# Rotation by position in pairs of heads, with the projection groups beside it divided differently

### What does this kernel compute?

```python
def _even_mixer(h, w_in, ret_norm_g, hg_norm_g, lb, w_out):
    rq, rk, rv, rg, gq, gf, gi, gg = _split_cols(h @ w_in, EV_SIZES)
    rq = _rotary(_split_heads(rq, RET_HEADS), pos)
    rk = _rotary(_split_heads(rk, RET_HEADS), pos) * (RET_DK ** -0.5)
    ret = _retention_chunkwise(rq, rk, _split_heads(rv, RET_HEADS))
    ret = _merge_heads(_head_layer_norm(ret, ret_norm_g)) * silu(rg)
    hg = _hgrn2_chunkwise(gq, gf, gi, lb)           # heads split
    hg = _merge_heads(_head_rms_norm(hg, hg_norm_g)) * silu(gg)
    return jnp.concatenate([ret, hg], axis=-1) @ w_out

def cd_mixer(...):                                   # in the second block
    q_l = axial_rope(q_l.reshape(B, T, GLA_HEADS, GLA_DK)) * GLA_DK ** -0.5
    k_l = axial_rope(k_l.reshape(B, T, GLA_HEADS, GLA_DK))
    la_l = log_decay(a_l, dec_w, dec_b)              # cumulative sums follow
    ...
```

### Which lines change?

VectorE takes two neighbouring tiles per operation: bank pair times sin, tile pair times cos, sum, each of 128x1024, with the tables read twice through a stride of zero. TensorE still multiplies tile by tile, but raises its semaphore after the second of a pair. A pair of banks is free again when the pair's sum is done. With six banks that is three pairs; with the two banks of the `cd` mixer it is one. There is one buffer for all pairs, so each pair's first operation waits for the last sum. In the even mixer the lane's spans become (17, 19.5) for the rotation and (19.5, 21.5) for the retention. The `cd` mixer's spans stay.

```diff
-def rotary(k, name, tiles, table, bufs, banks=tuple(range(8))):
+def rotary(k, name, x, table, bufs, banks):
...
-    def mm(pe, g, bank):
-        return pe.matmul(bank, rot, tiles[g], start=True, stop=True)
-
-    def evac(who, dve, g, bank, link):
-        x, b = tiles[g], bufs[:, g % 2, :]
-        link(dve.tensor_tensor(b, bank, sin, ALU.mult))
-        link(dve.tensor_tensor(x, x, cos, ALU.mult))
-        return dve.tensor_tensor(x, x, b, ALU.add)
-
-    pipeline(k, name, len(tiles), mm, evac, 0, owner=lambda g: "dve", banks=banks)
+    both = lambda t: ap(t, 0, [[0, 2], [1, SEQ]])
+    tiles = [(y, g) for y in x for g in range(y.shape[1])]
+    pairs, nb = len(tiles) // 2, len(banks) // 2
+    s_turned, s_chain, s_rotated = stage_sems(k, name, "pe:mm_done", "dve:dve_chain", "dve:dve_freed")
...
+    @block.tensor
+    def _(pe):
+        k.share("pe", 0.5 / len(tiles))
+        k.join(pe, "pe", "dve", "act", "pool")
+        for n in range(pairs):
+            for i in range(2):
+                y, g = tiles[2 * n + i]
+                k.share("pe", (2 * n + i) / len(tiles))
+                if n >= nb and i == 0:
+                    pe.wait_ge(*s_rotated(n - nb + 1))
+                ins = pe.matmul(k.ps[:, first_bank(n) + i, :], rot, y[:, g], start=True, stop=True)
+            ins.then_inc(*s_turned.up(1))
+
+    @block.vector
+    def _(dve):
+        link = Chain(dve, s_chain)
+        for n in range(pairs):
+            y, g = tiles[2 * n]
+            y = y[:, g:g + 2]
+            k.share("dve", 2 * n / len(tiles))
+            dve.wait_ge(*s_turned(n + 1))
+            if n:
+                dve.wait_ge(*s_rotated(n))
+            link(dve.tensor_tensor(bufs, k.ps[:, first_bank(n):first_bank(n) + 2, :], both(sin), ALU.mult))
+            link(dve.tensor_tensor(y, y, both(cos), ALU.mult))
+            dve.tensor_tensor(y, y, bufs, ALU.add).then_inc(*s_rotated.up(1))
...
-    lane.span = (17, 18.5)
-    rotary(k, "ret_rot", [rq[:, h] for h in range(n)] + [rk[:, h] for h in range(n)], rope, tmp, banks=six)
-    lane.span = (18.5, 20.5)
+    lane.span = (17, 19.5)
+    rotary(k, "ret_rot", (rq, rk), rope, tmp, six)
+    lane.span = (19.5, 21.5)
     retention_core(k, rq, rk, rv, decay, scs, rq)
...
-    rotary(k, "cd_rot", [qk[:, m, 0:SEQ] for m in range(4)], rope, tmp[:, 0:2 * SEQ].rearrange("p (a b) -> p a b", a=2),
-           banks=(0, 1))
+    rotary(k, "cd_rot", (qk[:, :, 0:SEQ],), rope, tmp[:, 0:2 * SEQ].rearrange("p (a b) -> p a b", a=2), (0, 1))
```

More of the change, by code:

```diff
@@ L2850, in bias_rows, with _ @@
         k.bank_free[b] = s_copied(1)
-def rotary(k, name, tiles, table, bufs, banks=tuple(range(8))):
+def rotary(k, name, x, table, bufs, banks):
     cos, sin, rot = table[:, 0:SEQ], table[:, SEQ:2 * SEQ], table[:, 2 * SEQ:2 * SEQ + P]
-    def mm(pe, g, bank):
-        return pe.matmul(bank, rot, tiles[g], start=True, stop=True)
-    def evac(who, dve, g, bank, link):
-        x, b = tiles[g], bufs[:, g % 2, :]
-        link(dve.tensor_tensor(b, bank, sin, ALU.mult))
-        link(dve.tensor_tensor(x, x, cos, ALU.mult))
-        return dve.tensor_tensor(x, x, b, ALU.add)
-    pipeline(k, name, len(tiles), mm, evac, 0, owner=lambda g: "dve", banks=banks)
+    both = lambda t: ap(t, 0, [[0, 2], [1, SEQ]])
+    tiles = [(y, g) for y in x for g in range(y.shape[1])]
+    pairs, nb = len(tiles) // 2, len(banks) // 2
+    s_turned, s_chain, s_rotated = stage_sems(k, name, "pe:mm_done", "dve:dve_chain", "dve:dve_freed")
+    block = k.block
+    first_bank = lambda n: banks[2 * (n % nb)]
+    assert all(banks[2 * i + 1] == banks[2 * i] + 1 for i in range(nb))
+    @block.tensor
[23 more added lines that the diff above has]
+            dve.tensor_tensor(y, y, bufs, ALU.add).then_inc(*s_rotated.up(1))
+    @block.scalar
+    def _(act):
+        for g in range(len(tiles)):
+            k.share("act", g / len(tiles))
+    for n in range(pairs):
+        for i in range(2):
+            k.bank_free[first_bank(n) + i] = s_rotated(n + 1)
```

### What does the profiler show before the change?

The page is one execution under the profiler, slowest core; times in us unless marked ns, Lnnn a source line. Parts: engine busy times, 40 slices in busy tenths (PEclk is TensorE's granted clock), DMA queues, the critical chain, the costliest instruction groups (busy, mean ns, idle before and its releaser), DMA issues. The chain is left out here.

```text
span 3286.5 us, 41324 instructions
## 1 busy us (share of the span) xinstructions
PE 3172.8 (97%) x17152; PEld 2626.3 (80%) x17152; DVE 1696.4 (52%) x2448; ACT 1203.8 (37%) x1840; POOL 1.2 (0%) x6
## 2 busy tenths in 40 slices
PE   8989999999999999999999998999999999899999
PEld 7867878888877787888887866799998777578887
DVE  5756546554434564555433347577763545442334
ACT  4315443222325444322234236453332433342222
POOL 0000000000000000000000000000000000000000
PEclk9999999999999999999999999999999999999999
DMA  4222326773231131677422400423325442033332
GB/s 152 65 68 86 124 65 180 183 182 110 92 117 65 39 116 65 176 182 181 129 90 71 110 13 1 126 77 115 104 91 183 146 131 79 10 110 100 97 115 77
DMA packets 427594, 346.87 MB, mean 106 GB/s; under 512 B 24072, under 2 KB 362568, under 8 KB 427152
## 3 DMA queue, kind: packets, MB, share of 16 engines
q1 hardware_dynamic: 411312, 334.96, 34.1%
q10 hardware_dynamic: 16096, 9.26, 1.2%
HBM read 333.39 MB, written 10.80 MB: 105 GB/s over the span
## 5 line engine op out<-in xcount | busy, mean ns | idle before, releaser
L379 DVE TENSOR_TENSOR w_lo<-raw,w_hi 128x1024 fp32r<-128x1024 f32 (+1 forms) x452 | 520.8, 1194 | 704.9 <-ACT w_hi L366 704.5
L366 ACT CAST w_hi<-raw 128x1024 fp32r<-128x1024 f32 (+1 forms) x452 | 441.5, 1027 | 960.5 <-PE ps L422 689.9
L420 PE MATMUL ps<-slots,w_hi 128*128 128x512 f32 (+1 forms) x1680 | 660.0, 393 | 9.9 <-DVE slots L2023 9.9
L422 PE MATMUL ps<-slots,w_lo 128*128 128x512 f32 (+1 forms) x1680 | 642.0, 382 | 0.0
L421 PE MATMUL ps<-slots,w_hi 128*128 128x512 f32 (+1 forms) x1680 | 641.6, 382 | 0.0
L420 PEld LDWEIGHTS ps<-slots,w_hi 128*128 128x128 f32 x1680 | 316.9, 189 | 81.1 <-issue 11.2
L421 PEld LDWEIGHTS ps<-slots,w_hi 128*128 128x128 f32 x1680 | 316.9, 189 | 64.0 <-issue 6.2
L422 PEld LDWEIGHTS ps<-slots,w_lo 128*128 128x128 f32 x1680 | 316.5, 188 | 61.9
L420 PE MATMUL ps<-hT_hi,w_hi 128*128 128x384 f32 (+3 forms) x592 | 207.1, 350 | 2.5 <-ACT arena L1130 1.8
L420 PE MATMUL ps<-w_hi,hT_hi 128*128 128x512 f32 x504 | 202.0, 401 | 6.9 <-DVE hT_lo L1811 4.5
L421 PE MATMUL ps<-hT_lo,w_hi 128*128 128x384 f32 (+3 forms) x592 | 201.9, 341 | 0.0
(11 more groups left out here) (440 smaller groups left out, 4965.1 us busy)
## 6 DMA issues: line engine op xcount, KB each, us to landing
scratch_sb<-in_ada_w SPq DMA_DIRECT2D x96, 512.0 KB, 6.3
raw<-in_ffn_w_in SPq DMA_DIRECT2D x88, 512.0 KB, 7.3
raw<-in_ffn_w_down SPq DMA_DIRECT2D x30, 1024.0 KB, 5.1
raw<-in_ffn_w_gate SPq DMA_DIRECT2D x44, 512.0 KB, 4.0
raw<-in_ffn_w_up SPq DMA_DIRECT2D x44, 512.0 KB, 5.2
raw<-in_ffn_w_out SPq DMA_DIRECT2D x20, 1024.0 KB, 5.1
raw<-in_xa_w_kv SPq DMA_DIRECT2D x16, 1024.0 KB, 5.4
raw<-in_ev_w_in SPq DMA_DIRECT2D x15, 1024.0 KB, 5.4
```

The costliest lines, as they stand in the source:

```text
L366: act.copy(self.split_chunk(c)[0][:, half], self.raw_chunk(c)[:, half]).then_inc(self.split_hi, 1)
L379: ins = dve.tensor_tensor(lo[:, half], self.raw_chunk(c)[:, half], hi[:, half].bitcast(F32), ALU.subtract)
L420: pe.matmul(out, w[0], x[0], start=first, stop=False, skip_group_check=more)
L422: return pe.matmul(out, w[1], x[0], start=False, stop=last, skip_group_check=more)
```

### What were the times without the change?

| | |
|---|---|
| device time, median of 3 runs | 3292.48 us (3289.79 to 3294.0) |
| time of the profiled execution, and its span | 3288.34 us, 3286.5 us |
| TensorE busy | 3172.8 us, 97% |
| VectorE busy | 1696.4 us, 52% |
| ScalarE busy | 1203.8 us, 37% |
| mean granted TensorE clock | 0.991 |
| rotation, VectorE's operations | 36 of 128x512, in two places (192.8 to 212.8 us, 2733.5 to 2744.5 us) |

### What was predicted before the run?

TensorE was taken to bound the kernel nearly everywhere. Even mixer +1.2, second rotation +1.3 and +4.9, clock +6.6 us made 14.0 us: 3302.3 us profiled, 3306 us as median, range 3296 to 3311.

### Faster or slower?

Run time stayed within half a per cent, up by 0.34%.

| | before | after |
|---|---|---|
| device time, median | 3291.25 us (20 runs, 3288.52 to 3298.75 and one of 8191.39) | 3302.11 us (20 runs, 3296.46 to 3312.4) |
| profiled execution, its span | 3288.34 us, 3286.5 us | 3312.4 us, 3310.5 us |
| mean granted TensorE clock | 0.991 | 0.987 |

The changed kernel is slower: ratio 1.0034, 95% interval 1.0028 to 1.0041, or 11.2 us (9.2 to 13.5). The forecast was 3306 us, with a range from 3296 to 3311. The profiled execution of after is the longest of its 20 runs, so its places are read one by one and its total isn't.

The account below looks back on a forecast made before the run.

Parts of the forecast that it names:

- First rotation: Even mixer: first score +1.4 us later, after a wait of 1.3 instead of 5.8 us; clock staying up returns -2.0 us.
- Retention: Even mixer's scores: third score waits for a decay behind split, cast and the first head's copy, +3.4 us.
- Norms: Even mixer, ahead of the out-projection: 5.5 us moved away, 3.8 us come back as a wait, -1.6 us.
- Second rotation: cd mixer: third tile waits for the first pair, +1.3 us; TensorE's chunk waits for the split behind four sums, +4.9 us.
- the second place, not the first, makes the loss: The cd mixer's rotation, not the even mixer, was to make 8.8 us of the 14 us loss.
- The clock: Half speed behind new waits of 3.4, 3.8 and 4.9 us: 1.7, 2.3 and 2.6 us, together +6.6 us.
- The rival of the late split that hurts nobody: cd mixer: TensorE's wait for the late split would be met; kernel not slower, 3292 to 3299 us, chance 0.14.
- The rival of the cheap pair: Both rotations: VectorE does two elements per cycle, 2.2 us a pair; 3302 us, chance 0.01.
- The rival in which the clock stays up: New waits come but clock stays up: sum 7.4 us, 3300 us; up in two or three waits, chance 0.22.
- The clock's loss in the retention: Even mixer, behind the 3.4 us wait in the scores: half speed was to cost 1.7 us.

Follow-up runs that it names:

- the one with both edits: Changed kernel with VectorE's split ahead of the four sums in the cd mixer and ScalarE's cast ahead of the first copy in the retention: 3290.15 us, ratio 1.0002.

### Why was the prediction right, point by point?

- **First rotation, +1.4 us and -2.0 us.** Measured +1.1 after a wait of 1.12 us, and the clock stayed at 1.00. From the first score to the product with v the changed even mixer takes 8.55 us, the old order 10.90 and 10.73 in two traces: 2.3 us come back, where the sum had 2.0. Both terms have the right sign and nearly the right size; a pair takes 3.75 us instead of 3.78.
- **Retention, +3.4 us.** The wait came at the third score, by the chain of copy, cast and split that was foretold, and is 2.92 us: the term was half a microsecond too large. Putting the cast first removes it.
- **Norms, -1.6 us.** The out-projection starts 29.55 us behind the first matmul instead of 31.05, after a wait of 3.76 us: -1.5. The shorter lane in the retention removes the wait.
- **Second rotation, +1.3 and +4.9 us.** Measured 1.10 and 4.67 us. With the clock the stretch is 8.5 us longer, where the sum had 8.8 (1.3 + 4.9 + 2.6). That "the second place, not the first, makes the loss" is shown by the two kernels that change one place each. Putting the split first takes 192.0 - 185.2 = 6.8 us away, the wait of 4.7 and 2.1 that are put down to the clock. Of the 1.7 us that the pairs still cost there, 1.1 is the wait at the third tile; the rest is within the spread of the rows.
- **The clock, +6.6 us.** In the even mixer the terms without the new falls of the clock come to 1.1 - 2.3 + 2.9 - 1.5 = 0.2 us as measured (1.2 in the sum). The stretch is 3.7 us longer, so these falls took about 3.4 us there (4.0 in the sum). In the `cd` mixer it took 8.5 - 1.1 - 4.7 = 2.7 us (2.6). Together 6.1 instead of 6.6: right as a mean, but not as a rule for one execution. Of the three executions with this even mixer the longest stretch is 4.0 us above the shortest. Of these 4.0 us, 2.8 lie between the wait in the scores and the norms: 0.50 was granted behind that wait in the changed kernel and 1.00 in the kernel with the split first. The other 1.2 lie behind the out-projection's wait, 0.53 against 0.72.

Together the terms gave 14.0 us, the stretches 12.2, the ratio 11.2 (9.2 to 13.5). Of the 3.9 us between 3306 and 3302.11, 1.2 are the median of before, 3291.25 us over 20 runs instead of 3292.48 over three. The terms were 1.8 us too large: 0.3 at the first score, 0.3 in what came back behind it, 0.5 in the retention, 0.4 in the second rotation and 0.5 of clock, less 0.1 at the norms (the rest is rounding). The remaining 0.9 us are less than this measurement tells.

The rival of the late split that hurts nobody is refuted by the 4.67 us wait. The rival of the cheap pair is refuted by 1.22 us. The rival in which the clock stays up is true of one wait of the three, in two of the four traces that have it.

One step of luck is in the sum. The clock's loss in the retention was taken as 1.7 us. From the product with v to the norms the three executions as changed are 0.3, 1.8 and 3.1 us longer than the old order and the wait of 2.92 us explain; only their mean is what the sum says.

### What carries over to other kernels?

When an edit changes how many steps a loop has, look at what else is hung on those steps: here the number of pairs moved a 2.4 us split behind 6.7 us of sums, and that cost more than everything the edit did to the operations themselves. Where a helper's work is put between the steps of a main stage, ask of each piece what it waits for and who waits for the work behind it, and place it ahead of long operations whose results nobody needs soon. An engine's filler work is worth most where the engine would otherwise wait: the group that was moved into the wait of 5.8 us uncovered 3.8 us beside the norms, and it paid once three quarters of a group had been moved there from the retention, where no new wait appeared for it.

### What did the runs show of the hardware that was not expected?

The same code with the same wait can keep TensorE's clock at 1.00 or be followed by a lower one. All kernels have a wait of 2.2 us in the `cd` mixer, and one of 1.8 us is the next. In the kernel with the new spans and single tiles, and then in the one with pairs and the old spans, whose code there is the same:

```profile
2785.54 1.52 PE L3815 MATMUL ps<-arena 128*128 128x512 f32 x3 [2.24 <-DVE arena L841]
...
2799.93 1.32 PE L3975 MATMUL ps<-arena,scratch_sb 64*64 64x128 f32 x40 [1.80 <-DVE X L4086]
```

```profile
2784.76 2.21 PE L3815 MATMUL ps<-arena 128*128 128x512 f32 x3 [2.24 <-DVE arena L841]
...
2800.86 1.38 PE L3975 MATMUL ps<-arena,scratch_sb 64*64 64x128 f32 x41 [1.79 <-DVE X L4086]
```

The second takes 16.10 us from wait to wait, the first 14.39. In the twelve traces it is 14.4 four times (before, after, and two more) and 16.0 to 16.1 eight times: 1.7 us with the same instructions, behind a wait of 2.2 us. It is the clock: over the 20 us around these waits 1.00 was granted in the kernel before and in the one with the new spans and single tiles, 0.91 in the one with the split first and in the one with pairs and the old spans. Behind the wait of 2.92 us in the scores the same is seen, in the clock itself; these are the rows of the changed kernel and of the kernel with the split first:

```profile
236.00:241.00 5.00, 5.00 (x12) 3.72 (x13) 1.83 (x5) 0.00 (x0) 0.00 (x0) 0.50 0.65 210
```

```profile
230.00:235.00 5.00, 5.00 (x22) 3.40 (x21) 1.47 (x5) 0.58 (x1) 0.00 (x0) 1.00 0.63 210
```

Both are busy throughout; the first has 12 matmul records and the second 22. Behind the waits of 3.8 us (six traces) and 4.7 us (three traces), 0.50 to 0.73 was granted over six microseconds every time. What decides behind the shorter waits stays open; it wasn't tried.

The largest throw is in code that no kernel here changes, ahead of the first rotation. In nine traces the first rotated tile starts at 190.5 to 192.7 us, in three at 197.8 to 198.3: the changed kernel, the one with only the even mixer changed, and the one with both edits. From 120 to 200 us 0.91 was granted in these three and 0.98 to 1.00 in the nine, and the longest wait of TensorE there, 2.2 us, is the same. Each of the three is the longest run of its kernel (3312.4, 3296.51 and 3301.81 us), which is also true of two of the nine. So 6.6 of the 24 us between the profiled executions of before and after lie ahead of the changed code. That throws of this kind make the whole spread of the changed kernel's runs (3296.46 to 3312.4) is argued, not shown.
